# Two-layer hybrid decoder on eight cores: the attention steps of all units put on one clock, projections at most one half a step, value products one step later

## The chip, the cores and the metric

The kernel runs on the eight cores of one Trainium2 chip. Each core takes one of the eight sequences of the batch and does all of its work alone; no data goes between cores. The metric is the device time in microseconds of the slowest core, lower is better. A core has TensorE (PE, with its weight loads PEld), VectorE (DVE), ScalarE (ACT), GpSimd (POOL) and SyncE (SP), each with its own instruction stream, in order; they wait for each other by semaphores.

## The reference, cut to what matters

Two layers over x of 2048 tokens by 1024. The parts that the change touches, per layer:

```python
h = rms_norm(x, attn_norm_g[l])
u_pool, dq, dk, dv, fq, fk, fv, fz, gz = split(h @ w_in[l])
y_pool = pool_mixer(u_pool, pool_w[l], pool_scale[l])        # windows 2, 4, 8, 16; 4 groups of 128
# differential attention: 4 heads, q1, q2, k1, k2 normed per head, partly rotated
a = softmax(q1 k1 / 8, causal) - lam * softmax(q2 k2 / 8, causal)
y_diff = rms_norm(a @ dv) * (1 - lam_init)                   # v of 128 columns
# forgetting attention: 8 heads of 64, q and k normed
F = cumsum(log_sigmoid(fz + b))
y_fox = softmax(q k / 8 + F_t - F_s, causal) @ fv
merged = sum(sigmoid(gates) * (branches @ w_branch))
x = x + merged @ w_out[l]
# then: RMSNorm, hierarchical experts (top 1 group of 4, top 2 of 4 experts), per-layer embedding
```

## The kernel before, in words

A layer has stages: norm and transposes into hT, attention, the branch merge with the output projection, routing, experts, the per-layer embedding. Only attention changes.

Attention works through eight **units**. Units 0 to 3 are the four differential heads, with two score maps each; units 4 to 7 are pairs of forgetting heads. A unit goes in **steps**: 36 for a differential head (query tile T of 256 columns against key pairs m up to T), 40 for a forgetting pair (query group of 512 against 128 keys). `FLAT` lists all 304 steps. In a step TensorE makes the scores (L788, in units 4 to 7 L799, with a causal mask at the diagonal, L792 and L802), ACT the exponential of them (L815, L817; L822, L824), and TensorE the value product (L846; L853). Scores use PSUM banks 0 to 3 in two pairs, the value products of a tile accumulate in banks 4 and 5.

At a **tile's end** DVE reads banks 4 and 5 (`out_dve`: reciprocal L871, a scale by lambda, a product, two fused products L884; in units 4 to 7 L899 and two products L903), and only then may the next tile's first value product start (semaphore `o_free`). For units 0 to 3 two square sums follow, a root on POOL (`subnorm_pool`, L913, L915) and the sub-norm on DVE (`subnorm_dve`, L922). Four finished tiles of 128 tokens are transposed on TensorE (`y_pe`, L930) and copied to yT (L935).

Beside its own steps, a unit carries the **projections of the next unit**: 16 token tiles, each of eight matmuls of 384 columns (q, k and v), cut in two **halves** of four (`proj_pe`, L657). DVE copies a tile out (`raw_dve`, L671 and L673 or L675). Four tiles are a group; for each: square on ACT (`square_act`), sums on DVE (L692), log and exp on ACT for the inverse root (L700, L702), the norm on DVE (L709), gain and rotation on POOL (`gain_pool`, L727 to L733, or L719), eight transposes on TensorE (`qk_pe`, L766), a copy to the QK buffer (L771). The units 4 to 7 also carry sixteen **pooling** parts: a product of eight matmuls of 512 columns (`pool_u_pe`, L573), a copy by ACT (L592), shifted sums on DVE (from L611), and one matmul with the group map (L581).

All these jobs (P, K, Y, U, W for projection tile, key/query transpose, output transpose, pooling product, pooling map) share PSUM banks 6 and 7 in turn: the order list `JOBS` gives each its bank, and a job waits until the one two before it has been copied out (`job_bank_free`).

What is done in which step is set by tables written out by hand: `HALVES` puts the 32 halves into the first 26 or 29 steps of a unit, two in each step of `START_STEPS`, which are the steps in which a new tile's value products begin. `K_AT`, `Y_AT`, `U_AT` and `W_AT` place the other jobs. Unit 0's projections have no steps to go beside: they run ahead of them, in the **lead** of attention, with all four groups' chains in program order, and among them the cumulated forget gates (two matmuls, 15 dependent adds, one more matmul). The score of step 0 waits for the last group (`k_copy` of group 3).

POOL also issues the loads: the unit's weights (`unit_load`, for the unit after next, at a unit's first step), and the conversion of expert weights to bf16 in memory (`weights_convert`, one eighth a unit).

## Time and profile before

| | us |
|---|---|
| median of 3 runs | 3105.79 |
| lowest, highest | 3101.5, 3151.06 |
| profiled execution, span of its slowest core (core 1) | 3093.8 |
| spans of the eight cores | 3061.8 to 3093.8 |
| lead of layer 0, from the last norm to the first exponential | 62 to 128 |
| steps of layer 0, first to last exponential | 128 to 724 |
| lead of layer 1 | 1599 to 1664 |
| steps of layer 1 | 1664 to 2254 |

| engine | busy us | share of the span |
|---|---|---|
| PE | 2551.6 | 82% |
| DVE | 1514.4 | 49% |
| ACT | 1213.5 | 39% |
| POOL | 899.0 | 29% |

The profile's page gives for its execution the span of the slowest core, from the first to the last instruction, and no other time; the median of the runs is 12.0 us above it. The share of busy time is an average over stages of different kinds, so the stretches of attention are read apart. TensorE's granted clock is given as a share of 2.4 GHz; it has two levels, 1.2 and 2.4 GHz, so a mean of 0.9 says that a fifth of the time was at the lower one.

### The profile page before, as it was taken

To read this page: it belongs to the slowest core of one execution; us is meant where nothing else is said; L and a number is where in the kernel's file an instruction comes from. 1 tells how busy PE (TensorE), PEld (TensorE's weight loads), DVE (VectorE), ACT (ScalarE), POOL (GpSimd) and SP (SyncE) were. 2 spreads that over 40 slices of the span, in tenths; PEclk is the share of its full clock that TensorE was granted. 3 is DMA by queue.
4 is the path that set the end of the run, shared out by engine and by line. 5 is a ranking of instruction groups with operands and counts; after the bars stand their busy time and mean duration, and the time that the engine had idled before them with its cause. 6 is when DMAs were issued, how large, how long until landed. Compare 5 with 4: busy or idle time off the path is not lost.

```text
span 3093.8 us, 52483 instructions; the slowest of 8 cores (3061.8 to 3093.8 us)
## 1 busy us (share of the span) xinstructions
PE 2551.6 (82%) x17861; PEld 1320.7 (43%) x17861; DVE 1514.4 (49%) x2970; ACT 1213.5 (39%) x1705; POOL 899.0 (29%) x1038
## 2 busy tenths in 40 slices
PE   3688888878999679996766888788789995999967
PEld 2355544443444334443333555444434443444433
DVE  3566654443454723333755666544434546233356
ACT  4255555563212422222542555555622124222234
POOL 4243344330111232212433343443311013222131
PEclk9799999989999879998987999999899997999989
DMA  7445444334633175657343333333255332666473
GB/s 151 43 48 65 54 52 56 45 43 67 118 40 36 63 211 198 203 179 177 78 128 52 52 52 52 53 56 61 37 94 86 40 38 89 225 206 202 155 185 127
DMA packets 212351, 302.78 MB, mean 98 GB/s; under 512 B 154992, under 2 KB 163712, under 8 KB 203392
## 3 DMA queue, kind: packets, MB, share of 16 engines
q0 software_dynamic: 179008, 215.53, 37.9%
q1 hardware_dynamic: 33088, 83.90, 7.5%
q8 instruction: 153, 2.51, 0.3%
q14 instruction: 102, 0.84, 0.1%
HBM read 340.57 MB, written 104.96 MB: 144 GB/s over the span
## 4 chain that ended last, share of the span: by engine, by line
PE 62%; DVE 12%; issue 11%; ACT 6%; DMA 5%; POOL 3%; DVEq 1%; ACTq 0%; another core or an unknown queue 0%; POOLq 0%; SPq 0%
PE PSa L1128 9%; PE PSa L657 7%; PE PSa L1449 6%; PE PSa L1471 6%; PE PSa L1454 6%; PE PSa L1133 5%; PE PSa L846 4%; PE PSa L1551 3%; DMA wsl<-w_branch 3%; PE PSa L573 2%; PE PSa L788 2%; PE PSa L1144 2%; PE PSa L799 2%; PE PSa L853 2%; DVE sm L692 1%
## 5 line engine op out<-in xcount | busy, mean ns | idle before, releaser
L657 PE MATMUL PSa<-wsl,hT 128*128 128x384 bf16 x2048 | 434.4, 347 | 39.2 <-DVE x_sb L673 18.6
L1128 PE MATMUL PSa<-hT,wsl 128*128 128x512 bf16 x1536 | 369.1, 384 | 19.6 <-DMA wsl<-w_branch 17.5
L1160 ACT ACTIVATE TB<-PSa 128x512 bf16<-128x512 f32 x192 | 114.7, 597 | 454.0 <-PE PSa L1128 452.3
L657 PEld LDWEIGHTS PSa<-wsl,hT 128*128 128x128 bf16 x2048 | 186.2, 103 | 198.5 <-issue 121.7
L815 ACT ACTIVATE x_sb<-PSa 128x1024 bf16<-128x1024 f32 x224 | 225.6, 1021 | 87.5 <-PE PSa L788 86.8
L846 PE MATMUL PSa<-x_sb 128*128 128x129 bf16 x2176 | 185.9, 232 | 85.5 <-ACT x_sb L815 42.3
L822 ACT ACTIVATE x_sb<-PSa 128x1024 bf16<-128x1024 f32 x224 | 223.3, 1022 | 57.9 <-PE PSa L799 55.1
L1128 PEld LDWEIGHTS PSa<-hT,wsl 128*128 128x128 bf16 x1536 | 150.8, 99 | 206.2 <-issue 29.9
L1496 DVE TENSOR_TENSOR TFa<-TFa,PSa 128x512 f32<-128x512 f32 x112 | 77.0, 688 | 286.3 <-PE PSa L1454 280.7
L846 PEld LDWEIGHTS PSa<-x_sb 128*128 128x128 bf16 x2176 | 149.7, 103 | 146.6 <-issue 128.7
L671 DVE COPY TFa<-PSa 128x256 f32<-128x256 f32 x256 | 107.8, 421 | 193.6 <-PE PSa L657 193.4
L1471 PE MATMUL PSa<-R,yT 128*128 128x512 bf16 x896 | 198.5, 383 | 4.0 <-DVE yT L1499 3.8
L1133 PE MATMUL PSa<-yT,wsl 128*128 128x512 bf16 x768 | 198.1, 380 | 0.0
L853 PE MATMUL PSa<-R,x_sb 128*128 128x65 bf16 x2176 | 127.9, 200 | 66.8 <-ACT x_sb L822 30.9
L1181 DVE TENSOR_TENSOR TB<-TB,PSa 128x512 bf16<-128x512 bf16 x128 | 88.1, 688 | 162.3 <-PE PSa L1133 158.3
L1108 POOL DMA_DIRECT2D wsl<-w_in x48 | 42.5, 886 | 422.8 <-PE PSa L1133 404.3
L853 PEld LDWEIGHTS PSa<-R,x_sb 128*128 128x128 bf16 x2176 | 107.2, 102 | 129.5 <-issue 109.2
L1551 PE MATMUL PSa<-wsl,hT 128*128 128x512 bf16 x512 | 125.4, 389 | 42.9 <-ACT hT L450 42.9
L757 POOL TENSOR_TENSOR R<-x_sb 128x260 bf16<-128x260 f32 (+3 forms) x64 | 137.4, 2167 | 66.7 <-PE PSa L853 66.7
L682 ACT ACTIVATE x_sb<-TFa 128x1024 bf16<-128x1024 f32 x64 | 67.6, 1057 | 226.7 <-DVE x_sb L673 132.6
L719 POOL TENSOR_TENSOR x_sb<-TFa,qkg 128x1024 bf16<-128x1024 f32 x32 | 75.2, 2350 | 251.1 <-DVE TFa L709 225.2
L1482 ACT COPY TFa<-PSa 128x512 f32<-128x512 f32 x56 | 32.8, 586 | 280.4 <-PE PSa L1444 163.5
(264 smaller groups left out, 4534.9 us busy)
## 6 DMA issues: line engine op xcount, KB each, us to landing
wgu_s<-moe_w_gu POOLq DMA_DIRECT2D x16, 2048.0 KB, 19.9
wsl<-w_in POOLq DMA_DIRECT2D x96, 256.0 KB, 5.3
y_s<-PR SPq DMA_DIRECT2D x38, 512.0 KB, 4.5
x_sb<-x SPq DMA_DIRECT2D x8, 2048.0 KB, 11.3
wdn_s<-moe_w_dn POOLq DMA_DIRECT2D x16, 1024.0 KB, 24.3
y_s<-yT SPq DMA_DIRECT2D x18, 512.0 KB
h_s<-yT SPq DMA_DIRECT2D x32, 256.0 KB, 2.4
x_s<-x_sb SPq DMA_DIRECT2D x4, 2048.0 KB, 7.3
```

Of the source, the lines that this page charges most:

```text
L657: ins = e.matmul(bk[:, 0:384], hT[:, k, tsl(t)], wv[:, k, 0:384], start=(k == 0), stop=(k == 7))
L757: ins = e.tensor_tensor(VP[T % 4][:, 0:n], Vf[u % 2][:, 0:n], decay[:, u - 4, 0:n, :, T].unsqueeze(3).to_broadcast([128, n, 2, 65]), ALU.mult)
L815: e.activation(P, PSa[:, b0:b0 + 2, :].rearrange("p b c -> p (b c)"), AF.Exp, scale=0.125).then_inc(*e_act.up(li, u, i))
L822: e.activation(P, PSa[:, b0:b0 + 2, :].rearrange("p b c -> p (b c)"), AF.Exp, scale=0.125).then_inc(*e_act.up(li, u, i))
L846: ins = e.matmul(pb[4 + j][:, a * 129:(a + 1) * 129], P[:, at:at + 128], Vd[u % 2][:, kb, :], start=(kb == 0 and a == 0), stop=(kb == 2 * ...
L853: ins = e.matmul(pb[4 + a][:, j * 65:(j + 1) * 65], P[:, at:at + 128], VP[(2 * T + j // 2) % 4][:, m, a, :], start=(m == 0 and j == 0), st ...
L1128: ins = e.matmul(pb[bg], wv[:, k, :], hT[:, k, qsl(q)], start=(k == 0), stop=(k == 7))
L1133: ins = e.matmul(pb[bb], wv[:, 8 + k, :], yT[:, n * 4 + k, qsl(q)], start=(k == 0), stop=(k == 3))
L1449: ins = e.matmul(pb[2 * fc], wv[:, k, fc * 128:(fc + 1) * 128], hTs[j % 2][:, k, :], start=(k == 0), stop=(k == 7))
L1454: ins = e.matmul(pb[2 * fc + 1], wv[:, k, 256 + fc * 128:256 + (fc + 1) * 128], hTs[j % 2][:, k, :], start=(k == 0), stop=(k == 7))
L1471: ins = e.matmul(pb[4 + ix % 3], ACT4[j % 2][:, c, tt * 128:(tt + 1) * 128], WD[c // 2][:, c % 2, cg * 512:(cg + 1) * 512], start=(c == 0) ...
L1551: ins = e.matmul(pb[ba], hT[:, k, tsl(t)], wv[:, k, :], start=(k == 0), stop=(k == 7))
```

## The change

All work of attention is placed on one list of steps, `SPAN`, from -30 (`LEAD`) to 303. The parts of the projections are spread evenly by `spread`: those of unit 0 over the steps -30 to 5, those of unit u+1 from six steps after the start of unit u to six steps after the start of unit u+1 (`EDGE`), with one cell a step, so that no step has two. Pooling products are cut in halves too and set among them, three a unit in units 4 to 6 and seven in unit 7 (before four in each). The value product of step n-1 comes in step n, after its jobs. Square, sum, root, norm and gain of a group come one step later against its end than before, the transposes nine steps behind it instead of eight. A score waits only for the group of keys and queries that its tile begins. The halo of pooling is made ahead of its sums. The forget cumulation goes to step 2, as four wide adds; the lambda parameters are loaded with the others at the start, and their arithmetic goes into the lead.

```diff
-        START_STEPS = ({1, 3, 6, 10, 15, 21}, {4, 12, 24})
-        HALVES = ([], [])
-        for kd, n in ((0, 26), (1, 29)):
-            for i_ in range(n):
-                HALVES[kd].extend([i_] * (2 if i_ in START_STEPS[kd] else 1))
-        GROUP_END = [[HALVES[kd][8 * g + 7] for g in range(4)] for kd in range(2)]
-        K_AT = tuple({GROUP_END[kd][g] + 8: g for g in range(4)} for kd in range(2))
...
+        def spread(parts, lo, hi):
+            cells = [n for n in range(lo, hi) for _ in range(room(n))]
+            return [(cells[k * len(cells) // len(parts)], part) for k, part in enumerate(parts)]
...
+        def fill_parts():
+            placed = spread(proj_parts(0), -LEAD, START[0] + EDGE)
+            for u in range(7):
+                parts = proj_parts(u + 1)
+                if u >= 4:
+                    for at, two in zip((26, 16, 6), reversed(pool_parts(3 * (u - 4), 3 * (u - 3)))):
+                        parts[at:at] = two
+                placed += spread(parts, START[u] + EDGE, START[u + 1] + EDGE)
+            tail = [part for two in pool_parts(9, 16) for part in two]
+            return placed + spread(tail, START[7] + EDGE, STEPS - 9)
...
+        K_AT = {n + 9: v for n, v in GROUPS_AT.items() if v}
+        W_AT = {n + 5: v for n, v in U_AT.items() if v}
...
+        def step_jobs(n):
+            jobs = [("K", u, g) for u, g in K_AT.get(n, [])]
+            if n in Y_AT:
+                jobs.append(("Y",) + Y_AT[n])
+            if n == FORGET_STEP:
+                jobs.append(("F", 0, 0))
+            jobs += [("W", g, q) for g, q in W_AT.get(n, [])]
+            parts = PARTS.get(n, [])
+            ends = [part for part in parts[0:1] if part[3]]
+            return ends + jobs + parts[len(ends):]
...
         def score_pe(e, li, u, i):
-            if i == 0:
-                e.wait_ge(*k_copy.at(li, u, 3))
+            T, m = (DSTEPS if u < 4 else FSTEPS)[i]
+            if m == 0 and (u >= 4 or T % 2 == 0):
+                e.wait_ge(*k_copy.at(li, u, T if u >= 4 else T // 2))
...
         def attention_pe(e, li):
...
+            for n in SPAN:
+                if n >= -1 and n + 1 < STEPS:
+                    score_pe(e, li, *FLAT[n + 1])
+                for job in step_jobs(n):
...
+                if n >= 1:
+                    value_pe(e, li, *FLAT[n - 1])
+            value_pe(e, li, *FLAT[STEPS - 1])
             y_pe(e, li, 7, 3)
...
         def attention_dve(e, li):
...
+            for n in SPAN:
...
+                if tile_end(n - 2) is not None:
+                    out_dve(e, li, *tile_end(n - 2))
...
+                for u, g in K_AT.get(n, []):
+                    qk_dve(e, li, u, g)
+                if n in Y_AT:
+                    yT_dve(e, li, *Y_AT[n])
+                for u, t in RAW_AT.get(n, []):
+                    raw_dve(e, li, u, t)
+                for u, g in groups_at(n - 3):
+                    sum_dve(e, li, u, g)
+                for u, g in groups_at(n - 5):
+                    norm_qk_dve(e, li, u, g)
...
+                for g, q in U_AT.get(n, []):
+                    pool_halo_dve(e, li, g, q)
+                for g, q in U_AT.get(n - 2, []):
+                    pool_u_dve(e, li, g, q)
+                if tile_end(n - 3) is not None and tile_end(n - 3)[0] < 4:
+                    subnorm_dve(e, li, *tile_end(n - 3))
...
         def attention_pool(e, li):
...
+            for n in SPAN:
+                u, i = FLAT[n] if n >= 0 else (-1, -1)
+                if i == 1:
                     if u < 7:
                         weights_convert(e, li, u)
...
+                if i == 7 and u < 6:
+                    unit_load(e, li, u + 2)
...
+                for v, g in groups_at(n - 5):
+                    gain_pool(e, li, v, g)
```

TensorE's queue in the lead of layer 0, from the last matmuls of the forget logits (L522) to the first score, before (L657 are projection matmuls, L766 key and query transposes, L529, L530 and L533 the forget cumulation, L788 scores):

```order
L522 MATMUL PSa<-wfz,hT 128x8 x24
L657 MATMUL PSa<-wsl,hT 128x384 x48
L529 MATMUL PSa<-TB,tri_f 128x128
L530 MATMUL PSa<-TB,ones_f 128x128
L657 MATMUL PSa<-wsl,hT 128x384 x16
L766 MATMUL PSa<-ident_b,x_sb 128x128 x8
L657 MATMUL PSa<-wsl,hT 128x384 x32
L766 MATMUL PSa<-ident_b,x_sb 128x128 x8
L657 MATMUL PSa<-wsl,hT 128x384 x16
L533 MATMUL PSa<-Gc,sel_last 128x128
L657 MATMUL PSa<-wsl,hT 128x384 x16
L766 MATMUL PSa<-ident_b,x_sb 128x128 x16
```

and now (L531 forget logits, L674 projections, L783 transposes, L806 scores):

```order
L531 MATMUL PSa<-wfz,hT 128x8 x24
L674 MATMUL PSa<-wsl,hT 128x384 x64
L783 MATMUL PSa<-ident_b,x_sb 128x128 x8
L674 MATMUL PSa<-wsl,hT 128x384 x32
L783 MATMUL PSa<-ident_b,x_sb 128x128 x8
L674 MATMUL PSa<-wsl,hT 128x384 x8
L806 MATMUL PSa<-x_sb 128x256 x2
```

The first score comes after 104 projection matmuls and two groups' transposes instead of after 128 and four.

TensorE's queue in unit 1 where tile 5 ends and tile 6 begins, before (L846 are value products; six of them are the last of tile 5, the eight after it the first of tile 6):

```order
L788 MATMUL PSa<-x_sb 128x256 x4
L657 MATMUL PSa<-wsl,hT 128x384 x4
L846 MATMUL PSa<-x_sb 128x129 x6
L788 MATMUL PSa<-x_sb 128x256 x4
L657 MATMUL PSa<-wsl,hT 128x384 x8
L846 MATMUL PSa<-x_sb 128x129 x8
```

and now (L864 value products, L806 scores):

```order
L806 MATMUL PSa<-x_sb 128x256 x4
L674 MATMUL PSa<-wsl,hT 128x384 x4
L864 MATMUL PSa<-x_sb 128x129 x6
L806 MATMUL PSa<-x_sb 128x256 x4
L674 MATMUL PSa<-wsl,hT 128x384 x4
L783 MATMUL PSa<-ident_b,x_sb 128x128 x8
L864 MATMUL PSa<-x_sb 128x129 x8
```

Between the two value products stand a score and one half (here also a group's transposes) instead of a score and two halves; each value product now belongs to the step before.

TensorE's queue in unit 4 around a pooling product, before (L573 the product, L930 the output transposes, L799 scores, L853 value products):

```order
L573 MATMUL PSa<-hT,R 128x512 x8
L657 MATMUL PSa<-wsl,hT 128x384 x4
L853 MATMUL PSa<-R,x_sb 128x65 x8
L799 MATMUL PSa<-x_sb 128x512 x2
L657 MATMUL PSa<-wsl,hT 128x384 x4
L853 MATMUL PSa<-R,x_sb 128x65 x8
L799 MATMUL PSa<-x_sb 128x512 x2
L930 MATMUL PSa<-ident_b,x_sb 128x128 x4
```

and now (L584 the product, L817 scores, L871 value products):

```order
L584 MATMUL PSa<-hT,R 128x512 x4
L871 MATMUL PSa<-R,x_sb 128x65 x2
L817 MATMUL PSa<-x_sb 128x512 x2
L871 MATMUL PSa<-R,x_sb 128x65 x8
L817 MATMUL PSa<-x_sb 128x512 x2
L584 MATMUL PSa<-hT,R 128x512 x4
```

The product is cut in two parts that lie two steps apart, and no projection half shares a step with either.

## Rows read from the trace of the kernel before

**Rows 1.** Busy time by stretch: us, busy (instructions) of each engine, PEclk, DMA share, GB/s.

```profile
62.00:128.00 66.00, 34.96 (x182) 19.23 (x182) 28.02 (x71) 8.66 (x17) 23.70 (x34) 0.76 0.22 20
128.00:425.00 297.00, 247.32 (x2483) 152.45 (x2482) 186.65 (x541) 160.87 (x193) 115.28 (x151) 0.93 0.49 55
425.00:724.00 299.00, 240.21 (x2228) 133.05 (x2226) 132.92 (x286) 172.52 (x229) 108.90 (x63) 0.90 0.45 53
2700.00:2800.00 100.00, 97.75 (x494) 44.35 (x493) 35.23 (x51) 23.86 (x37) 24.45 (x26) 1.00 0.62 204
```

**Rows 2.** Waits of TensorE, 128 to 425 us: total us, times, longest us.

```profile
PE PSa L846 <- ACT x_sb L815: 21.5, 16, 3.0
PE PSa L846 <- DVE x_sb L884: 20.5, 22, 2.0
PE PSa L766 <- POOL x_sb L733: 4.7, 5, 1.2
```

**Rows 3.** The same view, 425 to 725 us.

```profile
PE PSa L853 <- ACT x_sb L822: 15.6, 22, 1.4
PE PSa L930 <- ACT PR L592: 12.5, 6, 2.3
PE PSa L853 <- ACT x_sb L824: 9.9, 17, 1.1
PE PSa L853 <- DVE x_sb L903: 6.3, 7, 1.4
PE PSa L766 <- DVE x_sb L675: 4.4, 3, 2.3
```

**Rows 4.** Timeline, an undisturbed step of unit 1's kind: start us, us, instruction [idle before].

```profile
186.54 0.39 PE L788 MATMUL PSa<-x_sb 64*128 64x256 bf16 x4
186.86 0.82 PE L657 MATMUL PSa<-wsl,hT 128*128 128x384 bf16 x4
...
187.09 1.02 ACT L815 ACTIVATE x_sb<-PSa 128x1024 bf16<-128x1024 f32 x1 [0.51 <-PE PSa L788]
```

**Rows 5.** Timeline of TensorE in unit 5, an undisturbed step and its value product.

```profile
535.50 0.81 PE L657 MATMUL PSa<-wsl,hT 128*128 128x384 bf16 x4
...
536.82 0.82 PE L657 MATMUL PSa<-wsl,hT 128*128 128x384 bf16 x4
537.48 0.41 PE L853 MATMUL PSa<-R,x_sb 128*128 128x65 bf16 x8
```

**Rows 6.** Timeline of DVE and TensorE at a tile's end in unit 1.

```profile
264.06 1.21 DVE L692 TENSOR_REDUCE sm<-x_sb 128x16 f32<-128x1024 bf16 x1
...
265.62 0.52 PE L846 MATMUL PSa<-x_sb 128*128 128x129 bf16 x6
...
266.31 0.18 DVE L871 RECIPROCAL sm<-PSa 128x4 f32<-128x4 f32 x1 [1.05 <-PE PSa L846]
...
267.33 0.61 DVE L884 SCALAR_TENSOR_TENSOR x_sb<-PSa,sm,x_sb 128x128 f32<-128x128 f32 x2 [0.17 <-DVE x_sb L878]
...
268.08 1.02 PE L846 MATMUL PSa<-x_sb 128*128 128x129 bf16 x8 [1.62 <-DVE x_sb L884]
```

**Rows 7.** Timeline of TensorE and POOL in the lead of layer 0.

```profile
74.09 8.17 PE L657 MATMUL PSa<-wsl,hT 128*128 128x384 bf16 x32 [7.03 <-DVE x_sb L673]
...
111.55 3.96 PE L657 MATMUL PSa<-wsl,hT 128*128 128x384 bf16 x16
...
125.12 1.01 PE L766 MATMUL PSa<-ident_b,x_sb 128*128 128x128 bf16 x8 [9.17 <-POOL x_sb L733]
127.07 0.51 PE L788 MATMUL PSa<-x_sb 64*128 64x256 bf16 x4 [0.94 <-DVE x_sb L771]
...
121.00 1.40 POOL L727 TENSOR_TENSOR x_sb<-TFa,x_sb 128x256 f32<-128x256 f32 x2 [8.94 <-DVE TFa L709]
...
124.52 0.45 POOL L733 TENSOR_TENSOR x_sb<-x_sb 128x128 bf16<-128x128 f32 x1
```

More of the change, by code:

```diff
@@ L297, in emit @@
[L297 to L300 removed]
+        START = [flat_no[(u, 0)] for u in UNITS]
+        STEPS = len(FLAT)
+        LEAD = 30
+        EDGE = 6
+        POOL_PARTS = [divmod(n, 4) for n in range(16)]
         def nsteps(u):
@@ L303, in nsteps, with tile_end @@
             return 36 if u < 4 else 40
-        def kind(u):
-            return 0 if u < 4 else 1
-        def halves(u, i):
-            return [h for h in range(32) if HALVES[kind(u)][h] == i] if u < 7 else []
-        def tiles_done(u, i):
-            return [h // 2 for h in halves(u, i) if h % 2]
-        def groups_done(u, i):
-            return [t // 4 for t in tiles_done(u, i) if t % 4 == 3] if i >= 0 else []
-        def tile_end(u, i):
+        def tile_end(n):
+            if not 0 <= n < STEPS:
+                return None
+            u, i = FLAT[n]
@@ L348, in emit, with room, proj_parts, pool_parts @@
-        JOBS = bank_jobs()
+        def room(n):
+            return 1
+        def spread(parts, lo, hi):
+            cells = [n for n in range(lo, hi) for _ in range(room(n))]
+            return [(cells[k * len(cells) // len(parts)], part) for k, part in enumerate(parts)]
+        def proj_parts(u):
+            return [("P", u, t, half) for t in range(NT) for half in range(2)]
+        def pool_parts(lo, hi):
+            return [[("U", g, q, half) for half in range(2)] for g, q in POOL_PARTS[lo:hi]]
@@ L349, in emit @@
+        JOBS = [job[0:3] for n in SPAN for job in step_jobs(n) if len(job) == 3 or job[3] == 0] + [("Y", 7, 3)]
         job_no = {k: n for n, k in enumerate(JOBS)}
@@ L966, in attention_pe @@
+            value_pe(e, li, *FLAT[STEPS - 1])
             y_pe(e, li, 7, 3)
         def attention_act(e, li):
-            forget_act(e, li)
-            for g in range(4):
-                square_act(e, li, 0, g)
-                rstd_act(e, li, 0, g)
-            for u, i in FLAT:
-                exp_act(e, li, u, i)
-                if u == 0 and i == 8:
+            for n in SPAN:
+                if n >= 0:
+                    exp_act(e, li, *FLAT[n])
+                if n == -LEAD:
+                    forget_act(e, li)
+                if n == -12:
+                    lambda_act(e, li)
+                if n == 16:
```

270 lines of the change are left out of this document (102 added, 168 removed).

## Prediction

> **What bounds the kernel now.** I read the stretches first [rows 1]. The lead of layer 0, from 62 us to the first exponential near 128 us, holds 34.96 us of TensorE work in 66 us, at a mean clock of 0.76. The attention steps follow: 297 us for units 0 to 3, 299 us for units 4 to 7, TensorE busy in 247.32 and 240.21 us, at 0.93 and 0.90. No other engine is near: DVE has 186.65 us and ACT 172.52 us at most. So TensorE's own order and its waits set the time. Layer 1 has the same stages and nearly the same lengths (the table ahead of this).
>
> The waits of TensorE come next [rows 2, 3]. In units 0 to 3, value products waited 21.5 us for exponentials (L815) and 20.5 us for the accumulator banks to be read (L884); key/query transposes waited 4.7 us for POOL. In units 4 to 7 the exponentials cost 15.6 + 9.9 us, the output transpose behind a pooling copy (L592) 12.5 us, the accumulator (L903) 6.3 us, the copies of projections (L675) 4.4 us. The timeline then shows what an undisturbed step costs: in units 0 to 3 ACT shows the period, 0.51 us idle and 1.02 us of exponential, 1.53 us; a score takes 0.32 of it on TensorE (186.54 to 186.86) [rows 4]. In units 4 to 7 the same step takes 1.32 us (535.50 to 536.82), one projection half 0.66 of it (536.82 to 537.48) [rows 5].
>
> **The value products a step late.** Today value(n) follows score(n+1) and the step's jobs, so exp(n), 1.02 us long, has only the jobs as cover; a step with no projection leaves it bare. After the change exp(n) has a full step more. The 21.5 us and 25.5 us of [rows 2, 3] go: an exponential ends before the value product a step later, unless ACT itself is the limit. I keep 4 us for units 4 to 7, where unit 7's last nine steps have no job at all, and the exponential's 1.02 us exceed TensorE's 0.66 (1.32 less a half). Unit 7 gets three pooling products more, which units 4, 5 and 6 lose, and runs more evenly filled: no net change.
>
> **At most one half in a step.** This takes something away. The lag doesn't touch the wait at a tile's end: the last value product of a tile, then one score and the jobs, then the first of the next, as before. The chain there is in [rows 6]: six matmuls at 265.62, reciprocal at 266.31, the last bank read ending at 267.94, next value product at 268.08: 1.9 us from the end of one product to the start of the other. Score and one half cover 0.98 of it (0.32 + 0.66). Today tiles start with two halves, 1.64 us of cover, and the wait is 20.5 us over 32 tile ends. With one half I expect 0.9 us bare, and DVE late by a sum of 1.21 us [rows 6] or a like norm at one or two tile ends of eight: 1.1 us each, 32 x 1.1 = 35.2 us, **14.7 us more** per layer. Bounds: 0.3 us (as if two halves stood there) and 2.0 us, the longest wait of that row, 10 to 64 us in all. In units 4 to 7 the chain is shorter (reciprocal and two products on DVE); I take 0.6 us for 16 tile ends, 3 us more than the 6.3.
>
> **Norms behind their data.** A group's square, sum, root, norm and gain now start one step later, and its transpose is nine steps behind the group's end instead of eight. But steps become shorter, so four steps between norm and transpose are 6.2 us instead of 8. The gain on POOL runs from 121.00 to 124.97 us [rows 7], 3.97 us, behind a norm of some 1.2 us. That is just covered: 16 groups x 0.4 = 6.4 us against 4.7, **1.7 us more**; bounds 0 and 16 x 1.2 us (the longest such wait of [rows 2]). The pooling copy: its halo is moved ahead of the pooling sums on DVE, the product is cut in two halves, and the transpose of outputs is no longer two jobs behind it. The 12.5 us go, and 2 of the 4.4 us on L675, since a bank is asked for again after two steps.
>
> **Clock.** A mean of 0.93 over 297 us and 0.90 over 299 us, between the levels 1.2 and 2.4 GHz, is 42 and 60 us at the lower one (twice what is missing to 1). With TensorE busy in 80% of it, and half of that time lost, it costs 17 and 24 us. The stretch of 2700 to 2800 us, where TensorE has no waits, is at 1.00 [rows 1]. The drops came in stretches with waits, so I take half of this back, 8 and 12 us. The Trainium skill, TensorE: Matmul & The Clock Gate, A second HAM failure mode: psum-queue depth-cycling, speaks against that: regular micro-idles between groups of matmuls make the clock swing. By it the tile ends would keep the clock where it is, and the sum would be 40 us higher. The half is my choice between the two.
>
> **The lead.** Today all 32 halves of unit 0 and all four groups' chains come before the first score. They begin near 62 us; the DVE queue holds them until the lambda parameters land (7.03 us idle before 74.09). The last projection ends at 115.51, POOL's gain at 124.97, the transposes start at 125.12, the first score at 127.07 [rows 7]: a group's chain takes 9.6 us from its last matmul to its transposes. The 15 carries on DVE become four wide adds behind step 2. The change needs groups 0 and 1 ahead of score 0, and 27 halves. Two tiles take 3.96 us at mixed clock [rows 7], so group 0 ends near 70; its transposes come at 79.5, their copy (0.7) and the copy of tile 7, which stands behind it on DVE, by 81; group 1's chain then takes 9.6 us and 1 us of tile copies between its parts: transposes at 91.5, copies by 93.5; three halves at 1.0 us, and score 0 is at about 97. Against 127.07 that is **30 us less**; bounds 15 (half the clock all along, each chain 5 us longer behind DVE) and 38 (group 1's chain under group 0's). Five halves now lie in unit 0's steps, 5 x 0.66 = 3.3 us.
>
> The parameter load moves to the parameters at the start, where SP has nothing behind it. Unit weights are issued at step 7 behind the expert-weight conversions of step 1 on POOL's queue, and used 35 steps, some 55 us, later. I cost that at nothing; if the conversion's traffic held them, the start of a unit's projections would wait.
>
> **Sum per layer.** Units 0 to 3: -21.5 + 14.7 + 1.7 - 8 = -13. Units 4 to 7: -25.5 + 4 - 12.5 + 3 - 12 - 2 = -45. Halves in steps +3. Lead -30. Together -85, twice -170. From the profiled 3093.8 us that gives 2923.8. The median of the runs is 12.0 us over that span, and I add it: **2936 us**, 5.5% less.
>
> **Rivals.**
> - *The waits only change place.* Each wait taken from the exponential returns at the tile ends and transposes, since TensorE, DVE and POOL form one loop by the step. The lead alone pays: 3093.8 - 60 + 12 = 3046. For it: at tile ends the exponential's wait and the bank's wait overlap, [rows 2] books each to the last to come. Against it: units 4 to 7 have 16 tile ends against 32, and their 38 us of waits are of another kind. 12%.
> - *The clock stays up throughout.* With tile ends at the 20.5 us of today and all 41 us of clock back, per layer -38.5 in units 0 to 3, -59 in the others, +3 and -33: -127.5, or 2851. For it: 1.00 at 2700 us. 13%.
> - *Slower: DVE held at the sub-norm.* DVE's sub-norm of a tile waits for POOL, which works in order and may be in a 4.0 us gain [rows 7]; DVE then reads neither banks nor projections. If each of the 64 tile ends of the first four units (both layers) lost 4.0 us, that is 256 against 170 gained: 3192. It decides from 170 / 64 = 2.7 us a tile end. Against it: the sub-norm is as many steps behind its tile as before, and the longest wait on L884 is 2.0 us; at shorter steps one in eight may meet a gain. 5%.
> - *The forecast*, 70%, from 2875 to 3005 by the bounds: tile ends at 0.6 or 1.6 us (32 us either way), clock (40), lead (16 to 30), not all one way at once.
>
> The range reaches to the clock rival below and nearly to the first above: **2848 to 3035**; outside lie the slower rival, most of the first and the tail of the clock rival. About 2%, 62 us, is what can be told from no change. Faster by more (under 3043.7): the forecast, the clock rival and half the first, 0.88 after a small discount for what I don't see; same 0.08; slower 0.04.
>
> **What would show it.** The first exponential of layer 0 near 97 us, its steps then near 541 us in place of 596 (units 0 to 3 near 286, units 4 to 7 near 255). Waits of value products on the exponentials nearly gone; waits on the bank reads in units 0 to 3 risen to about 35 us per layer, in more cases than 22; L592's wait on transposes gone; mean clock of the steps about 0.95. I'd be wrong if the value product's wait on ACT stood as before, if transposes waited over 1 us per group, or if the clock fell with the waits spread evenly.

## The result

| | before | after |
|---|---|---|
| runs, us | 3101.5, 3105.79, 3096.62 | 3049.63, 3047.15 |
| span of the slowest core in the profile | 3093.8 (core 1) | 3047.9 (core 0) |
| ratio of times, with its 95% interval | 1 | 0.9838 [0.9807, 0.9868] |

The forecast was 2936 us, its range 2848 to 3035; the time lies above both. In some executions of every kernel the cores of one die ran at a lower clock and took longer; they are left out of every time and comparison here, and where too few others remain, times stand without a ratio.

The table shows where the time went. Its lengths are read from the exponentials of layer 0 (from the first of a unit to the first of the next, in unit 7 to its last), as the median over the eight cores; "lower" is the time within the steps at the lower clock, and "sums" the duration of VectorE's shifted pooling sums over both layers.

| kernel | first exp | units 0-3 | unit 4 | 5 | 6 | 7 | lower | sums |
|---|---|---|---|---|---|---|---|---|
| before | 128.7 | 294.9 | 80.3 | 78.1 | 80.8 | 57.3 | 85 | 56.5 |
| after | 100.7 | 291.3 | 70.8 | 77.8 | 78.1 | 73.9 | 88 | 91.0 |
| e1 wait in GpSimd | 99.9 | 288.7 | 68.8 | 69.3 | 71.1 | 71.4 | 65 | 69.5 |
| e2 no lag | 100.4 | 331.2 | 71.7 | 74.8 | 77.6 | 72.5 | 104 | 86.4 |
| e3 two halves | 95.5 | 281.6 | 70.0 | 71.4 | 72.7 | 73.1 | 53 | 87.3 |
| e4 four parts | 101.3 | 292.6 | 73.4 | 80.4 | 84.8 | 75.3 | 106 | 123.6 |
| e5 before, products meet sums | 129.1 | 298.3 | 87.0 | 88.4 | 94.8 | 71.6 | 134 | 111.0 |
| e6 before, products behind sums | 128.6 | 294.7 | 83.8 | 82.6 | 87.1 | 61.8 | 99 | 56.5 |
| e7 e1 and e3 together | 96.2 | 280.8 | 67.9 | 64.6 | 70.3 | 64.1 | 28 | 66.5 |
| e8 e1 and e4 together | 100.0 | 289.1 | 69.6 | 68.0 | 73.7 | 64.5 | 70 | 60.5 |
| e9 before, lag alone | 128.8 | 302.9 | 77.7 | 73.9 | 77.7 | 52.3 | 61 | 60.8 |
| e10 e7, tighter wait | 96.0 | 280.7 | 68.1 | 66.1 | 74.7 | 69.7 | 36 | 63.3 |
| e11 before, lag and pairs | 127.5 | 306.8 | 77.8 | 75.6 | 76.7 | 53.1 | 79 | 60.6 |
| e12 e7 again | 96.2 | 281.6 | 67.8 | 64.6 | 67.9 | 64.2 | 26 | 66.5 |

So the lead is all that was gained: 28 us in layer 0, 24 in layer 1. The steps together take 592 us in place of 591 by the table. Units 0 to 3 gained 4 us and unit 4 10 us; unit 7, with three more pooling products, lost 17.

The stretches of the changed kernel, columns as in [rows 1]:

```profile
62.00:101.00 39.00, 27.66 (x159) 14.33 (x156) 17.57 (x43) 7.51 (x13) 13.47 (x23) 0.84 0.38 34
101.00:396.50 295.50, 244.69 (x2492) 151.49 (x2492) 187.30 (x549) 159.82 (x196) 107.48 (x157) 0.94 0.47 55
396.50:701.00 304.50, 232.85 (x2229) 137.66 (x2251) 164.24 (x297) 175.82 (x231) 121.00 (x70) 0.90 0.38 53
```

Against [rows 1] TensorE is busy for 7 us less in units 4 to 7 and yet they take 5.5 us more. The clock is where it was. VectorE is busy for 164.24 us instead of 132.92, with 11 more instructions: that is the line to follow.

TensorE's waits in units 0 to 3 of the changed kernel (as [rows 2]):

```profile
PE PSa L864 <- DVE x_sb L902: 30.5, 26, 2.8
PE PSa L806 <- ACT x_sb L833: 10.4, 15, 0.9
PE PSa L864 <- issue: 3.8, 3, 2.0
PE PSa L948 <- DVE x_sb L690: 3.0, 3, 1.0
PE PSa L674 <- DVE x_sb L690: 1.6, 1, 1.6
```

No value product (L864) waits for an exponential any more. The waits for bank reads rose from 20.5 to 30.5 us, and a new one stands in the second line: scores (L806) wait for the exponential two steps back, whose pair of score banks they need. Waits in units 4 to 7 (as [rows 3]):

```profile
PE PSa L871 <- DVE x_sb L921: 30.0, 11, 7.0
PE PSa L674 <- DVE x_sb L692: 14.2, 8, 3.9
PE PSa L674 <- ACT PR L604: 5.1, 3, 2.0
PE PSa L584 <- ACT PR L604: 4.6, 2, 4.4
PE PSa L871 <- DVE x_sb L902: 4.1, 1, 4.1
PE PSa L674 <- DVE x_sb L788: 2.8, 3, 0.9
PE PSa L593 <- DVE PR L640: 2.8, 1, 2.8
```

The 25.5 us for exponentials are gone as well. The output transposes no longer wait for the pooling copy, but others do: projections and pooling products wait 5.1 + 4.6 us for it (L604), where the transposes had waited 12.5. And TensorE waits for VectorE: 30.0 us in only 11 places for the reads of the accumulator, up to 7.0 us at once, where before it was 6.3 us in 7 places, and 14.2 us for copies of projections (L692).

One of these, in unit 6, in the timeline (core 0; start us, us, instruction, idle before it):

```profile
548.29 2.35 POOL L736 TENSOR_TENSOR x_sb<-TFa,qkg 128x1024 bf16<-128x1024 f32 x1 [16.95 <-DVE TFa L726]
...
550.37 0.28 DVE L692 COPY x_sb<-PSa 128x128 f32<-128x128 f32 x1
550.57 5.09 DVE L629 TENSOR_TENSOR PR<-PR 128x527 f32<-128x527 f32 x2
...
551.67 3.41 POOL L774 TENSOR_TENSOR R<-x_sb 128x780 bf16<-128x780 f32 x2
555.83 0.69 DVE L640 SCALAR_TENSOR_TENSOR PR<-PR 128x512 bf16<-128x512 f32 x1 [0.17 <-DVE PR L629]
556.44 0.20 DVE L917 RECIPROCAL sm<-PSa 128x8 f32<-128x8 f32 x1
556.81 0.76 DVE L921 TENSOR_TENSOR x_sb<-PSa,sm 128x256 bf16<-128x256 f32 x2 [0.17 <-DVE sm L917]
...
557.82 0.60 PE L871 MATMUL PSa<-R,x_sb 128*128 128x65 bf16 x8 [6.75 <-DVE x_sb L921]
```

Two pooling sums of VectorE (L629) take 5.09 us. GpSimd's products of decay and values (L774) run from 551.67 to 555.08; the sums end at 555.66. The second of them, 4.29 us long, begins at 551.37, 0.3 us ahead of the first product and beside a load that GpSimd issues, and is held all the same. The tile's output stands behind them on VectorE, and TensorE waits 6.75 us. The same instruction over the whole trace (count: min/median/max ns), before and after:

```profile
L611 DVE TENSOR_TENSOR PR<-PR x80: 699/707/710, 445.0 to 2250.4; 128x527 f32<-128x527 f32 x32, 128x526 f32<-128x526 f32 x24, 128x524 f32<-128x524 f32 x16, 128x520 f32<-128x520 f32 x8
```

```profile
L629 DVE TENSOR_TENSOR PR<-PR x80: 695/706/4296, 430.4 to 2197.8; 128x527 f32<-128x527 f32 x32, 128x526 f32<-128x526 f32 x24, 128x524 f32<-128x524 f32 x16, 128x520 f32<-128x520 f32 x8
```

The median is the same, the longest is six times as long. The difference that ends the sums of a part, which reads two tensors in SBUF as well, shows the same, before and after:

```profile
L622 DVE SCALAR_TENSOR_TENSOR PR<-PR x24: 691/693/694, 465.2 to 2251.2; 128x512 bf16<-128x512 f32 x24
```

```profile
L640 DVE SCALAR_TENSOR_TENSOR PR<-PR x24: 691/692/4295, 452.5 to 2198.7; 128x512 bf16<-128x512 f32 x24
```

Its 24 instructions take 27.5 us in place of 16.6; the column "sums" leaves that out. In the trace of the kernel before, the sums ran in steps 7 to 9, 16 to 18, 28 to 30 and 34 to 37 of a unit, GpSimd's products in steps 0 to 5, 12 to 15 and 27: never together. The new spread put sums into steps 2, 11, 14, 16 and 31, where they were held beside products or gains.

### The profile page after: what moved, and what is told of

Read it like the earlier page. It is cut to its first block, busy times and chain, and to the rows that moved or that the text cites. A ratio compares the mean times of both kernels' runs of the same rounds, so it can differ in the third digit from the quotient of the medians.

```text
span 3047.9 us, 52288 instructions; the slowest of 8 cores (3013.1 to 3047.9 us)
## 1 busy us (share of the span) xinstructions
PE 2498.9 (82%) x17663; PEld 1315.1 (43%) x17857; DVE 1557.8 (51%) x2952; ACT 1213.5 (40%) x1705; POOL 886.6 (29%) x1037
## 4 chain that ended last, share of the span: by engine, by line
PE 62%; DVE 14%; issue 10%; DMA 6%; ACT 5%; POOL 2%; DVEq 1%; ACTq 0%; POOLq 0%; SPq 0%
PE PSa L1129 9%; PE PSa L674 9%; PE PSa L1472 6%; PE PSa L1450 6%; PE PSa L1455 6%; PE PSa L1134 5%; PE PSa L1552 3%; DMA wsl<-w_branch 3%; PE PSa L864 3%; DVE PR L629 2%; PE PSa L817 2%; PE PSa L1145 2%; PE PSa L871 2%; PE PSa L806 2%; PE PSa L584 1%
## 5 line engine op out<-in xcount | busy, mean ns | idle before, releaser
L674 PE MATMUL PSa<-wsl,hT 128*128 128x384 bf16 x2048 | 454.0, 352 | 59.0 <-DVE x_sb L692 28.6
L674 PEld LDWEIGHTS PSa<-wsl,hT 128*128 128x128 bf16 x2048 | 179.9, 103 | 193.1 <-issue 129.6
L1129 PEld LDWEIGHTS PSa<-hT,wsl 128*128 128x128 bf16 x1536 | 151.0, 99 | 206.1 <-issue 30.6
L864 PE MATMUL PSa<-x_sb 128*128 128x129 bf16 x2176 | 178.6, 225 | 66.6 <-DVE x_sb L902 62.5
L1497 DVE TENSOR_TENSOR TFa<-TFa,PSa 128x512 f32<-128x512 f32 x112 | 77.0, 688 | 280.7 <-PE PSa L1455 241.7
L864 PEld LDWEIGHTS PSa<-x_sb 128*128 128x128 bf16 x2176 | 146.3, 100 | 116.7 <-issue 94.9
L871 PE MATMUL PSa<-R,x_sb 128*128 128x65 bf16 x2176 | 128.2, 201 | 70.4 <-DVE x_sb L921 60.6
L871 PEld LDWEIGHTS PSa<-R,x_sb 128*128 128x128 bf16 x2176 | 114.4, 103 | 123.1 <-issue 91.6
L774 POOL TENSOR_TENSOR R<-x_sb 128x260 bf16<-128x260 f32 (+3 forms) x64 | 140.5, 2217 | 84.1 <-PE PSa L871 83.0
L736 POOL TENSOR_TENSOR x_sb<-TFa,qkg 128x1024 bf16<-128x1024 f32 x32 | 77.8, 2432 | 249.5 <-DVE TFa L726 249.5
L1472 PEld LDWEIGHTS PSa<-R,yT 128*128 128x128 bf16 x896 | 87.4, 99 | 114.5 <-issue 13.9
## 6 DMA issues: line engine op xcount, KB each, us to landing
wgu_s<-moe_w_gu POOLq DMA_DIRECT2D x16, 2048.0 KB, 16.6
```

Source lines behind the costliest of these rows:

```text
L674: ins = e.matmul(bk[:, 0:384], hT[:, k, tsl(t)], wv[:, k, 0:384], start=(k == 0), stop=(k == 7))
L774: ins = e.tensor_tensor(VP[T % 4][:, 0:n], Vf[u % 2][:, 0:n], decay[:, u - 4, 0:n, :, T].unsqueeze(3).to_broadcast([128, n, 2, 65]), ALU.mult)
L864: ins = e.matmul(pb[4 + j][:, a * 129:(a + 1) * 129], P[:, at:at + 128], Vd[u % 2][:, kb, :], start=(kb == 0 and a == 0), stop=(kb == 2 * ...
L871: ins = e.matmul(pb[4 + a][:, j * 65:(j + 1) * 65], P[:, at:at + 128], VP[(2 * T + j // 2) % 4][:, m, a, :], start=(m == 0 and j == 0), st ...
L1129: ins = e.matmul(pb[bg], wv[:, k, :], hT[:, k, qsl(q)], start=(k == 0), stop=(k == 7))
L1472: ins = e.matmul(pb[4 + ix % 3], ACT4[j % 2][:, c, tt * 128:(tt + 1) * 128], WD[c // 2][:, c % 2, cg * 512:(cg + 1) * 512], start=(c == 0) ...
```

## The experiments

**Theory A**: a pooling sum of VectorE is held while GpSimd works on data in SBUF, and what stands behind it makes TensorE wait. **Theory B**: the load put into unit 7 is the cause. **Theory C**, for units 0 to 3: the lag pays, and the even spread of halves takes the gain back at the tile ends.

### e1: GpSimd waits for the sums

```diff
+        def sums_done(e, li, n):
+            past = [v[-1] for k, v in sorted(U_AT.items()) if v and k + 2 <= n]
+            if past:
+                e.wait_ge(*pu_diff.at(li, *past[-1]))
 # and ahead of each decay_v_pool and gain_pool of step n:
+                    sums_done(e, li, n)
```

> The changed kernel, with one thing added: before each product of exponential decay and values, and before each gain, POOL waits until DVE has finished the pooling sums that stand at or before the same step. Theory A (DVE's pooling sums, which read two tensors in SBUF, are held while a POOL product reads SBUF): the sums (L629 in the changed kernel), 91.1 us in all with single ones of 4.3 us, come back to about 0.71 us each, 57 us in all; the waits of 7 us for the accumulator at step 2 of units 6 and 7 fall to under 2 us, and the kernel gets 15 to 30 us faster than the changed one (3020 to 3035, ratio 0.972 to 0.978). Theory B (unit 7 is long because of the work put into it, the wait at step 2 only shows it): unit 7 stays at 74 to 76 us and the time at 3045 to 3055. Theory C (POOL is as critical as DVE there): the sums get short, but the values' product comes later by as much, and the time stays.

Measured: 3000.34 and 3002.37 us, the kernel before on that chip 3090.5 (median of seven). Units 5 and 6 fell by 8.5 and 7.0 us, the sums from 91.0 to 69.5 us. TensorE's wait for the reads in units 4 to 7:

```profile
PE PSa L876 <- DVE x_sb L926: 20.3, 11, 4.3
PE PSa L674 <- DVE x_sb L692: 2.7, 3, 0.9
```

30.0 and 14.2 us became 20.3 and 2.7, and the pooling differences are back at 16.6 us. An added wait made the kernel 47 us faster, where 15 to 30 were expected of theory A; the two other readings of the expectation, by which the time stays, are out. Two details missed: the sums did not come back to 57 us, as in unit 7 some are still held for 3.0 and 4.0 us, and the longest wait for the reads is 4.3 us and not under 2. The waits for the pooling copy stay: projections still wait 5.1 us for it, and the matmuls with the group map (L593) another 5.9:

```profile
PE PSa L593 <- ACT PR L604: 5.9, 2, 4.9
PE PSa L674 <- ACT PR L604: 5.1, 3, 2.0
```

### e2: the value product back in its own step

```diff
-                if n >= 1:
-                    value_pe(e, li, *FLAT[n - 1])
-            value_pe(e, li, *FLAT[STEPS - 1])
+                if n >= 0:
+                    value_pe(e, li, *FLAT[n])
 # out_dve, subnorm_dve and subnorm_pool one step earlier as well
```

> The changed kernel with the value product back in its own step, and the reading of the banks and the sub-norm a step earlier with it; all else as changed. If the lag took away the 47 us a layer of waits on exponentials, they come back, most of all in the steps without a half: 20 to 45 us a layer, 3090 to 3140, ratio 0.995 to 1.01. If the lag is worth nothing because steps without a job are limited by ACT and the two pairs of score banks anyway: within 8 us of the changed kernel, 3041 to 3058.

Measured: 3113.51 and 3117.57 us. Units 0 to 3 took 331 us, 40 more than with the lag; units 4 to 7 took 297, 4 less. The waits in units 0 to 3:

```profile
PE PSa L864 <- DVE x_sb L902: 57.7, 28, 4.1
PE PSa L864 <- ACT x_sb L833: 14.3, 14, 1.2
```

The first reading is right. The lag helps tile ends too, which the prediction denied: with it the wait for reads is 30.5 us, without it 57.7. In the traces of layer 0 VectorE begins the reads of a finished tile on average 1.1 us behind its last product without the lag and 0.5 with it; what keeps VectorE busy there was not followed up.

### e3: two halves where a tile starts

```diff
-            cells = [n for n in range(lo, hi) for _ in range(room(n))]
-            return [(cells[k * len(cells) // len(parts)], part) for k, part in enumerate(parts)]
+            two = [n for n in range(lo, hi) if 0 <= n < START[4] and tile_end(n - 2) is not None]
+            rest, others, acc, cells = len(parts) - 2 * len(two), hi - lo - len(two), 0, []
+            for n in range(lo, hi):
+                if n in two:
+                    cells += [n, n]
+                else:
+                    acc += rest
+                    cells += [n] * (acc // others)
+                    acc %= others
+            return list(zip(cells, parts, strict=True))
```

> The changed kernel with two halves in each step of units 0 to 3 in which a tile's first value product stands, and the other halves spread over the other steps (so there are more steps with none). If one half is too little cover at tile ends: the waits on the last bank read, 30.7 us a layer, fall to 15 to 20 us, and the kernel gains 8 to 12 us a layer, 3025 to 3035. If the steps without a half give it back (a score waits for an exponential two steps before, 0.6 to 0.85 us each, 10.4 us a layer now): these waits rise to over 20 us and the time stays at 3045 to 3055.

Measured: 2996.8 us, ratio 0.9683 [0.9651, 0.9715]. Units 0 to 3 fell by 10 us and the lead by 5. The waits there, on core 3:

```profile
PE PSa L872 <- DVE x_sb L910: 27.3, 24, 2.6
...
PE PSa L814 <- ACT x_sb L841: 4.5, 7, 0.7
```

Both forecasts missed, on the good side: the waits for reads fell from 30.5 to 27.3 us and not to 15 to 20, the scores' waits for exponentials fell from 10.4 to 4.5 instead of rising, and the time is under the 3025 to 3035 us named. Units 5 and 6 fell by 6.4 and 5.4 us though the sums hardly changed (87.3 us): all parts moved by a little there, and no run tells which of it paid.

### e4: four pooling products in every unit

```diff
-                    for at, two in zip((26, 16, 6), reversed(pool_parts(3 * (u - 4), 3 * (u - 3)))):
+                    for at, two in zip((29, 20, 12, 4), reversed(pool_parts(4 * (u - 4), 4 * (u - 3)))):
-            tail = [part for two in pool_parts(9, 16) for part in two]
-            return placed + spread(tail, START[7] + EDGE, STEPS - 9)
+            tail = [part for two in pool_parts(12, 16) for part in two]
+            return placed + [(START[7] + i, part) for i, part in zip((9, 10, 15, 16, 20, 21, 25, 26), tail)]
```

> The changed kernel with four pooling parts a unit, as before, in place of three and seven; their steps move with it. Theory B (work in unit 7): unit 7 falls from 74 to 76 us to 62 to 66, units 4 to 6 get 1.7 to 2 us longer each, 5 us a layer gained, 3035 to 3042. Theory A (the hold of DVE by POOL): what counts is where the sums stand against the decay products at steps 1, 6, 14; here they stand at 4, 13, 23, 33, so those at 4 and 13 should be free or nearly, the sum over them near 60 us, and the gain larger, 15 to 25 us a layer, 3000 to 3020.

Measured: 3069.5 us, ratio 0.9945 [0.9897, 0.9993]. Unit 7 lost three products and took 75.3 us, no less than the 73.9 of the changed kernel; the sums reached 123.6 us. Load alone (theory B) doesn't explain unit 7. Theory A's forecast missed too: it took the sums at steps 4 and 13 for free, but in the trace they run in steps 5 and 14, beside GpSimd's products; one sum is held for 6.12 us there.

### e5 and e6: the overlap put into the kernel before

Each adds one wait to the unchanged kernel, ahead of three of a unit's decay products:

```diff
+        def meet(e, li, u, i):
+            if (u, i) in U_AT:
+                e.wait_ge(*pu_copy.at(li, *U_AT[u, i]))     # e6: pu_diff
 # step 6: meet(e, li, u, 5); step 14: meet(e, li, u, 14); step 26: meet(e, li, u, 26)
```

> The kernel BEFORE, with one wait added: GpSimd starts its decay-times-values products of steps 6, 14 and 26 (units 4 to 7) only when ScalarE's copy of the pooling product of that place is done, the same event that starts VectorE's pooling sums. Nothing else differs; 0.71 us sums (40 of them in a layer, 56.6 us over both) and the two products of 2.4+2.8, 3.3+3.7 and 0.6+1.1 us now start together. Theory A (a VectorE sum and a GpSimd product, both reading the SBUF, exclude one another): the first sum of a unit's place is held or the second one is; sums of up to 4 us, their total from 56.6 to 90 to 130 us, and units 5 to 7 some 3 to 8 us longer each, 20 to 50 us over both layers (ratio 1.006 to 1.016). Theory B (the changed kernel's slower units 5 to 7 come from the work that was put there, not from the overlap): sums stay at 0.71 us, ratio 1.000 to 1.003.

> As the run before it, but GpSimd waits for the end of the pooling sums and their difference, not for the copy ahead of them: its products start 2 to 4 us later still, and never beside a sum. Theory A: sums at 0.71 us, total 56.6, time as the kernel before (ratio 0.998 to 1.004), since the products have ten steps until they are read. A rival, that GpSimd being late by itself costs (its gains and sub-norms come later): this one is slower than the run before it.

Measured on one chip, where the kernel before took 3095.7 us: e5 3187.7 us, ratio 1.0265 [1.0195, 1.0335], more than expected; e6 3134.3 us, 1.0125 [1.0052, 1.0197]. In e5 (core 1, unit 6), one place:

```profile
649.02 8.52 DVE L611 TENSOR_TENSOR PR<-PR 128x527 f32<-128x527 f32 x3 [0.78 <-ACT PR L592]
657.72 0.69 DVE L622 SCALAR_TENSOR_TENSOR PR<-PR 128x512 bf16<-128x512 f32 x1 [0.17 <-DVE PR L611]
```

```profile
649.18 7.80 POOL L761 TENSOR_TENSOR R<-x_sb 128x1820 bf16<-128x1820 f32 x2 [8.15 <-ACT PR L592]
```

Three sums of 0.71 us take 8.52. Taken one by one, the second lasts 3.58 and the third 4.02 us, and each ends 0.56 us behind the end of a product (652.85 and 656.98): a sum of 0.71 us alone, so nearly all of it came when the product was through. The whole trace of e5 and of e6:

```profile
L611 DVE TENSOR_TENSOR PR<-PR x80: 699/708/4021, 448.4 to 2346.8; 128x527 f32<-128x527 f32 x32, 128x526 f32<-128x526 f32 x24, 128x524 f32<-128x524 f32 x16, 128x520 f32<-128x520 f32 x8
```

```profile
L611 DVE TENSOR_TENSOR PR<-PR x80: 699/707/710, 449.0 to 2296.6; 128x527 f32<-128x527 f32 x32, 128x526 f32<-128x526 f32 x24, 128x524 f32<-128x524 f32 x16, 128x520 f32<-128x520 f32 x8
```

So theory A holds: with the overlap 111.0 us of sums, without it 56.5, and 53 us between the two kernels, though GpSimd is later still in the faster one. What TensorE waits for in units 4 to 7 of e5 is VectorE's work behind the held sums, with this line the longest:

```profile
PE PSa L657 <- DVE yT L939: 21.7, 6, 5.8
```

But e6 was expected at no change and is 1.25% slower. The rival named there is true in part: e6 isn't slower than e5, but GpSimd being late costs by itself, here 39 us. In the waits of units 4 to 7 of e6 two lines show it:

```profile
PE PSa L770 <- POOL x_sb L719: 10.3, 3, 3.8
...
PE PSa L857 <- POOL R L761: 5.4, 2, 3.3
```

Key and query transposes wait for a late gain, and value products for late decay products.

### e7 and e12: both edits that paid

> The changed kernel with both of the edits that paid alone: GpSimd's decay products and gains wait for the pooling sums, and steps in which a tile starts in units 0 to 3 take two halves. Alone they gave 3000.3 and 2996.8 us on the chip where the kernel before took 3093.8. If they take away different things (units 5 to 7 by the one, units 1 and 2 and the lead by the other): units 1, 2 near 68 us as with the halves, units 5 to 7 near 70 as with the wait, steps of layer 0 near 558 us, and 2955 to 2970 us, ratio 0.955 to 0.960. If both took away the same thing, the time at the lower clock that followed long waits: 2985 to 2995, ratio 0.966 to 0.969.

> The best version, two halves at tile starts and GpSimd behind the pooling sums, again in five rounds and on another chip: before it measured 0.9541 [0.9497, 0.9585]. With the tighter gate the ratio was 0.9647 [0.9601, 0.9693], measured on another chip than this one had been. If the gate is what differs: 0.950 to 0.958 here as well. If the chip was: 0.960 to 0.969.

Measured: 2957.1 us, ratio 0.9541 [0.9497, 0.9585], and on another chip 2951.6 us, 0.9526 [0.9502, 0.955]. The first reading of e7 is right: the two edits take away different things. This is the best version, 4.7% ahead of the kernel before and 3% ahead of the changed one. The stretches of e7, core 1:

```profile
95.00:377.00 282.00, 237.11 (x2505) 147.34 (x2503) 194.05 (x556) 161.53 (x197) 110.42 (x155) 0.98 0.50 56
377.00:645.00 268.00, 225.08 (x2253) 130.11 (x2254) 143.16 (x297) 173.47 (x230) 118.27 (x70) 0.97 0.55 60
```

Against the changed kernel the two stretches are 50 us shorter (600.0 to 550.0). TensorE's busy time fell by 15.3 of them (477.5 to 462.2), with as many matmuls: that part is the clock, at 0.98 and 0.97. The other 35 us are waits. Over the kernels the time at the lower clock goes with TensorE's idle time in these steps (median of the cores): 144 us idle and 134 lower in e5, 108 and 85 before, 85 and 26 in e12. Not in every one: e9 is idle for 113 us and only 61 are lower.

### e8: even load with the wait

> The changed kernel with four pooling products in each of units 4 to 7 as in the kernel before (it has three, three, three and seven), and with GpSimd waiting for the sums. Without the wait the four-part version had units 5 and 6 at 80.4 and 84.8 us, unit 7 at 75.3 and 123.6 us of sums. Theory A: without the overlap sums fall to 57 to 70 us, units 5 and 6 to 72 to 76, and unit 7, with three products less (about 2.1 us of TensorE each), falls from 71.4 to 62 to 66 us: ratio 0.965 to 0.972, about the same as the wait alone, since work only changes its place. Theory B (where the products lie matters by itself): unit 7 falls as said, but units 4 to 6 do not grow by as much, ratio under 0.962; or unit 7 stays above 70.

Measured: 2998.4 us, ratio 0.9675 [0.963, 0.972]. Unit 7 fell to 64.5 us, where e4 had 75.3, and units 4 to 6 grew by 2.1 us against e1. The reading that counts on the overlap alone (0.965 to 0.972) is right. So with the holds out of the way three products cost unit 7 about 7 us; moving them to even shares gained 4.8 us a layer by the table (275.8 against 280.6), too little to tell in the times.

### e9 and e11: the lag alone

e9 takes the kernel before and issues value(n) a step later; e11 also moves the pairs of halves with it:

```diff
-                value_pe(e, li, u, i)
+                if g >= 1:
+                    value_pe(e, li, *FLAT[g - 1])
+            value_pe(e, li, *FLAT[-1])
 # outputs, sub-norms and output transposes one step later; e11 besides:
-        START_STEPS = ({1, 3, 6, 10, 15, 21}, {4, 12, 24})
+        START_STEPS = ({2, 4, 7, 11, 16, 22}, {5, 13, 25})
```

> The kernel BEFORE with the late value products alone: value(n) is issued behind score(n+2)'s step, a tile's output and sub-norm a step later on every engine, the output transposes one step later. Projections keep their places (two halves in steps in which a tile starts), and so does the lead. Before: TensorE waits for exponentials 21.5 us in units 0 to 3 of layer 0 and 25.5 us in units 4 to 7. Theory (the lag pays where the tile starts keep two halves; the even spread took the gain back in units 0 to 3): exponential waits nearly gone, tile ends at about 20 us as before, units 0 to 3 from 295 to 277 to 284 us, units 4 to 7 down by 5 to 20 us, first exponential unchanged at 128 us, ratio 0.977 to 0.987. Rival (the waits only change place, to scores that wait for the exponential two steps back and to tile ends): units 0 to 3 down by under 5 us, ratio 0.993 to 1.000.

> The kernel before with the late value products, as in the run before, and its pairs of projection halves moved with them: two halves in steps 2, 4, 7, 11, 16, 22 of units 0 to 3 (5, 13, 25 of the others) in place of 1, 3, 6, 10, 15, 21 (4, 12, 24). With the lag alone units 0 to 3 took 303 us (295 before): the first value product of a tile is issued one step later, so the pair no longer stood between it and the last product of the tile ahead, and TensorE waited 30.6 us for bank reads in 26 places (before 20.5 in 22). If the pair's place decides: bank waits back to 18 to 23 us, score waits for exponentials from 11.5 to under 6 us, units 0 to 3 at 278 to 288 us, ratio 0.975 to 0.987. If the lag only changes the place of the waits whatever the halves do: units 0 to 3 stay near 300 us, ratio 0.993 to 1.002.

Measured: e9 3091.66 and 3097.28 us beside 3094.4 of the kernel before; e11 3089.95 and 3096.26 beside 3099.5. Both are no change. Units 0 to 3 got 8 and 12 us longer, units 4 to 7 15 and 13 shorter. The waits in units 0 to 3 of e11, core 2, to their end at 434.3 us:

```profile
PE PSa L846 <- DVE x_sb L884: 25.9, 23, 3.3
PE PSa L788 <- ACT x_sb L815: 14.0, 13, 3.3
PE PSa L766 <- POOL x_sb L733: 10.4, 6, 3.2
```

Moving the pairs brought the bank waits down (32.2 us in e9, where the expectation of e11 has 30.6, read to 8 us short of the end of unit 3), but not the time. Of the 21.5 us that value products had waited for exponentials, 14.0 are back as waits of scores, and transposes wait 10.4 us for GpSimd, before 4.7. The first reading of both runs missed: in this half of the steps the rival was right, and units 0 to 3 even got longer. The four kernels side by side, units 0 to 3 in us:

| | halves packed into 26 steps | halves spread evenly |
|---|---|---|
| value product in its step | 295 (before) | 331 (e2) |
| a step late | 303 (e9) | 291 (after), 282 with pairs (e3) |

In these units neither edit pays alone; alone the spread costs 36 us and the lag 8. Together they gain 4, so an account that adds them up can't come out. (e2, e3 and after also carry five halves in unit 0 and have the groups' chains a step later, so their column is not the spread by itself.)

### e10: a tighter wait

```diff
-            past = [v[-1] for k, v in sorted(U_AT.items()) if v and k + 2 <= n]
+            past = [v[-1] for k, v in sorted(U_AT.items()) if v and k + 1 <= n]
```

> The best version so far (two halves at tile starts, GpSimd behind the pooling sums) with the gate set one step tighter: GpSimd also waits for the sums of the pooling product that ended one step ahead, not two. In the profile of the looser one two sums of unit 7 in each layer were still held, 2.67 us beside a gain and 3.42 us beside a decay product, with a TensorE wait of 3.6 us behind them. If holds alone decide: these fall to 0.71 us, total of the sums from 66.5 to about 57 us, unit 7 of each layer 2 to 5 us shorter, 2947 to 2955 us, ratio 0.951 to 0.954. If GpSimd being later costs in its turn (as when it waited for the sums in the kernel before, 38 us): unit 7 no shorter or others longer, ratio 0.954 to 0.962.

Measured: 2987.6 us, ratio 0.9647 [0.9601, 0.9693]. It isn't the chip, for the looser wait gave 0.9526 on yet another (e12). The second reading named is right, and the cost is larger than it said: units 5 to 7 took 210.5 us, in e7 199.0, and the sums fell only from 66.5 to 63.3 us. In unit 7 the decay product that met a sum in step 15 was pushed to step 18, where the next part's sums were held for 2.46 and 4.03 us. GpSimd was late for the transposes as well, in units 4 to 7 of core 0:

```profile
PE PSa L796 <- POOL x_sb L744: 7.6, 4, 3.3
```

## Why the prediction was wrong

- **Lead, -30 us**: right, nearly to size. The first exponential is at 100.7 us (forecast 97), 28 us earlier; 24 in layer 1.
- **Exponential waits, -21.5 and -25.5 + 4**: they left the value products, as said. In units 0 to 3, 10.4 us came back as scores waiting for the exponential two steps back. The prediction had set that aside with the words "unless ACT itself is the limit" and priced it for unit 7 alone. In a step without a half TensorE has less to do (an estimate from [rows 4]: 1.53 less 0.66, so 0.87 us) than the exponential's 1.02 us, and units 0 to 3 have four such steps each.
- **Tile ends, +14.7**: 30.5 us, with 3.8 more that the profile gives to no engine, against a forecast of 35.2. The size was right, the reason not whole: e2 shows that the lag shortens these waits too, which stand at 57.7 us without it. That the total still came out is in part chance.
- **Transposes, +1.7**: no wait for GpSimd's gains is left in either half, 4.7 us better than before and not 1.7 worse.
- **Output transposes, -12.5, and copies of projections, -2**: both failed. The transposes' wait for the pooling copy is gone, but the copy comes no sooner for others: 9.7 us of waits for it stand at projections and pooling products (11.3 with two smaller rows), so the term is worth about 1 us. The copies of projections cost 14.2 us in place of 4.4, and 2.7 in e1, where most holds are gone.
- **Units 4 to 7, -45**: this is the step that failed. They took 4 us more by the table. The prediction moved VectorE's pooling sums by steps and costed that at nothing; it asked what waits for them, not what runs beside them. The held sums cost 34.5 us of VectorE over both layers and the held differences 10.9 more, and e1 gives back 20.0 us of units 4 to 7 in each layer by keeping most of them apart. It also put the three products more in unit 7 at "no net change": e8 shows about 7 us of load there, which even shares gained back only in part. With the clock (12 us) and the pooling copy (some 11 us) these terms come near the 49 us that are missing, but they are not independent, and no run takes the last two alone.
- **Clock, -20**: failed too. The lower level lasted 88 us per layer, before 85. The half that I took back rested on the waits being gone, and they were not. The reading that I set against it was right: TensorE was idle for 117 us in the steps of layer 0, before 108, and the clock stayed. When e7 took waits away (85 us), the clock rose to 0.98 and 0.97. The Trainium skill (TensorE: Matmul & The Clock Gate, A second HAM failure mode: psum-queue depth-cycling) says that frequent micro-idles between groups of matmuls make the clock swing between its levels; the traces agree.
- **The rivals**: "the waits only change place" (3046, at 12%) gives the two times within 4 us. In units 0 to 3 its mechanism is what e9 and e11 show. In units 4 to 7 the new waits had another cause than the loop it named, so that its number is met so closely is in part luck: units 4 and 7, at -10 and +17 us, happen to cancel, and its 60 us for the lead were 52. The slower rival, VectorE held at the sub-norm, did not come: the longest such wait in units 0 to 3 is 1.2 us, and it needed 2.7 at every tile end. In the sum of the clock rival -59 and -33 stand where the terms of the forecast give -57 and -30 (2861 in place of 2851).

Together the lead gives -52 us and the steps of both layers +3, which is 49 of the 53 us by which the runs differ. With the sums kept from GpSimd's products and pairs left at tile starts (e7), a kernel that was not the one forecast, the ratio is 0.954 where 0.945 was forecast.

What stays open: which waits make the clock fall, since no run changed the clock alone; why the lag shortens the waits at tile ends; what of e3 shortened units 5 and 6; and how much of e6's 39 us comes from the gains and how much from the decay products.

## What to carry to other kernels

When a change moves an instruction to another step, list what the other engines do in that step, not only who waits for it. VectorE instructions with two operands in SBUF are to be kept apart from GpSimd's products; the sign is one shape whose median stands while its longest is several times longer. In units 0 to 3 a late product and evenly spread filler for TensorE were worth something only together (in units 4 to 7 the late product alone took off 15 us): cover taken from one place must be put where the next wait is, and such terms don't add up. A wait in a queue can be a gain (e1) or a loss (e6, e10); one step in its placing decided it here.

## What the chip showed

- A sum of two SBUF operands on VectorE (128 x 527, float32, 0.71 us) that begins while a product or a gain of GpSimd runs ends 0.56 us behind it and lasts up to 4.3 us (6.1 across three products in e4); a product can be held in its turn, 4.16 us where it takes 3.7 alone. The difference at the end of the sums does the same, 4.3 us in place of 0.69. The Trainium skill (SBUF — State Buffer, Who interferes with whom) says that a VectorE instruction with two SBUF inputs contends with a GpSimd instruction that reads SBUF, for ports that only one of them can hold; e5 and e6 agree, 111.0 against 56.5 us of sums.
- TensorE's clock: in the steps of layer 0, 134 us at the lower level with 144 us of idle time, the most (e5), 85 with 108 in the kernel before, 26 with 85 (e12).
